# Two gate groups of tile 0 trade places with the transposes of tile 1's second block

**Profile.** One profiled execution on the slowest core, in us unless ns is written; L12 is line 12 of the kernel. 1 busy time (PEld: TensorE's weight loads), 2 busy tenths in 40 slices (PEclk: granted clock), 3 DMA queues, 4 the chain that ended last, 5 costly groups with the idle time before them and its releaser, 6 DMA issues.

```text
span 280.5 us, 5092 instructions; the slowest of 8 cores (276.9 to 280.5 us)
## 1 busy us (share of the span) xinstructions
PE 254.2 (91%) x1639; PEld 119.7 (43%) x1639; DVE 157.7 (56%) x236; ACT 166.7 (59%) x282; POOL 84.0 (30%) x84
## 2 busy tenths in 40 slices
PE   4349859989896999999999999999999999999995
PEld 1245424543342484455355445443533444333342
DVE  1562463349558773427978984235557434178852
ACT  3435797979798855287768443335876633465410
POOL 0610000015788685000135581000235740004110
PEclk9999988999999999999999998899999999999999
DMA  6999999391003999600440113025513740045133
GB/s 155 283 171 210 223 216 156 131 289 42 0 0 40 145 238 242 163 0 11 141 154 5 65 49 124 2 70 227 192 70 117 244 150 6 1 162 214 75 152 150
DMA packets 11450, 35.66 MB, mean 127 GB/s; under 512 B 2000, under 2 KB 2672, under 8 KB 11281
## 3 DMA queue, kind: packets, MB, share of 16 engines
q1 hardware_dynamic: 7871, 27.04, 28.3%
q0 software_dynamic: 3264, 8.00, 18.2%
q10 hardware_dynamic: 290, 0.30, 0.6%
HBM read 34.66 MB, written 11.21 MB: 163 GB/s over the span
## 4 chain that ended last, share of the span: by engine, by line
PE 72%; DVE 7%; ACT 5%; issue 5%; DMA 4%; POOL 4%; SPq 0%; DVEq 0%; ACTq 0%; POOLq 0%
PE B L692 37%; PE B L770 16%; DMA xb<-xh 4%; PE B L687 3%; PE BS L724 3%; PE B L652 3%; PE BDEN L740 3%; POOL pta L1161 2%; PE BPV L744 2%; DVE hn L972 2%; POOL ptb L1161 1%; PE B L673 1%; PE B L702 1%; DVE dT L1014 1%; PE B L714 1%
## 5 line engine op out<-in xcount | busy, mean ns | idle before, releaser
L692 PE MATMUL B<-hT,win 128*128 128x512 bf16 x544 | 129.2, 385 | 0.9 <-DVE hT L979 0.5
L692 PEld LDWEIGHTS B<-hT,win 128*128 128x128 bf16 x544 | 52.0, 99 | 63.3 <-issue 8.8
L770 PE MATMUL B<-wout,mixT 128*128 128x512 bf16 x256 | 60.5, 380 | 0.0
L1172 POOL TENSOR_TENSOR mixT<-rden,sga 128x512 bf16<-128x512 f32 x16 | 22.3, 1396 | 105.2 <-DVE rden L1055 105.2
L1041 DVE TENSOR_TENSOR PT<-PT,cstf 128x1024 bf16<-128x1024 bf16 x32 | 26.9, 841 | 24.1 <-ACT PT L936 24.1
L936 ACT ACTIVATE PT<-BS 128x1024 bf16<-128x1024 f32 x32 | 32.7, 1021 | 10.9 <-PE BPV L744 8.7
L1161 POOL TENSOR_TENSOR pta<-uT 128x527 f32<-128x527 f32 x16 | 18.6, 1164 | 67.0 <-ACT uT L899 46.8
L770 PEld LDWEIGHTS B<-wout,mixT 128*128 128x128 bf16 x256 | 23.7, 98 | 29.7 <-issue 4.4
L972 DVE SCALAR_TENSOR_TENSOR hn<-xb,st,nwb_s 128x1024 bf16<-128x1024 f32 x16 | 21.4, 1338 | 9.6 <-ACT st L871 8.6
L652 PE MATMUL B<-cstf,hn 128*128 128x128 bf16 (+1 forms) x144 | 12.6, 240 | 9.9 <-DVE hn L972 9.7
L1074 DVE TENSOR_TENSOR ysb<-B,xr 128x512 f32<-128x512 f32 x24 | 16.4, 685 | 9.1 <-PE B L770 8.7
(11 more groups left out here) (123 smaller groups left out, 285.7 us busy)
## 6 DMA issues: line engine op xcount, KB each, us to landing
xb<-xh SPq DMA_DIRECT2D x16, 512.0 KB, 9.5
y<-ysb SPq DMA_DIRECT2D x15, 512.0 KB, 2.9
xr<-xh SPq DMA_DIRECT2D x12, 512.0 KB, 4.4
win<-w_in POOLq DMA_DIRECT2D x9, 512.0 KB, 24.2
wout<-w_out POOLq DMA_DIRECT2D x8, 256.0 KB, 11.2
nks<-ck SPq DMA_DIRECT2D x3, 256.0 KB, 4.8
nvs<-cv SPq DMA_DIRECT2D x3, 256.0 KB, 4.8
ysb<-xh SPq DMA_DIRECT2D x1, 512.0 KB, 12.7
```

What stands on the lines that cost most here:

```text
L692: ins = h.matmul(bank[:, 0:T], win[:, j, k, :], H[:, k, 0:T], start=(k == 0), stop=(k == 7))
L770: ins = h.matmul(bank[:], mixT[src % 2][:, m, b * 128:(b + 1) * 128], wout[:, m, nh * 512:(nh + 1) * 512], start=(m == 0), stop=(m == 7))
L1172: h.tensor_tensor(out=mixT[t % 2][:, 0:4, b * 128:(b + 1) * 128], in0=rden[:].rearrange("p (c q) -> p c q", c=4), in1=sga[:, :, b * 128:(b ...
```

**Old kernel.**

| | us |
|---|---|
| median of 3 runs | 282.89 |
| lowest and highest | 282.79, 300.69 |
| the profiled execution, slowest core (core 1), span | 280.5 |
| spans of the 8 cores | 276.9 to 280.5 |
| PE busy | 254.2 (91%) |
| ACT busy | 166.7 (59%) |
| DVE busy | 157.7 (56%) |

**Reference program.**

```python
z = rms(x, norm_w) @ w_in            # 1024 -> q 512 | k 128 | v 128 | g_a 512 | u 512 | g_p 512
a = window_attention(rms(q), rms(k), v, sinks)      # window 128, blocks of 128 queries
p = (trailing_means(u; 2, 4, 8, 16) - u) @ w_pool * pool_scale
y = x + concat(a * silu(g_a), p * silu(g_p)) @ w_out
```

**Modification.** Two planned landing times are lowered: that of the fourth piece of `w_in` asked for (gate groups 0 and 1) from 35.6 to 30.4, and that of the fifth (gate groups 2 and 3) from 36.5 to 34.7. No instruction is added, removed or resized by hand; the plan's order around them changes, on TensorE and on the engines that read its results.

```diff
 WORDER = [0, 3, 4, 5, 6, 1, 8, 2, 7]
-LANDED = [9.9, 13.7, 27.9, 35.6, 36.5, 41.5, 42.8, 43.2, 43.3]
+LANDED = [9.9, 13.7, 27.9, 30.4, 34.7, 41.5, 42.8, 43.2, 43.3]
```

**Forecast.** TensorE was taken to bound most of the kernel, but from 36 to 60 us to be idle or fed by ScalarE. ScalarE's 2.56 - 1.37 = +1.2 us set the loss: 282.9 + 1.3 = 284.2 us, range 281.3 to 286.2.

**Effect.** Run time went up by 1.1%.

| | before | after |
|---|---|---|
| median, us | 283.51 (4 runs) | 286.23 (4 runs, 285.71 to 286.76) |
| ratio to before | | 1.0112 (95% interval 1.0077 to 1.0148) |
| span of the profiled execution, slowest core | 280.5 | 285.1 (core 6) |
| spans of the 8 cores | 276.9 to 280.5 | 280.1 to 285.1 |

A forecast was written before the change was run, and what follows sets the result against it.

The forecast's parts named there:

- the 1.37 us of waiting that was to go: ScalarE ahead of its first SiLU: its 1.37 us wait for TensorE was to go.
- the slow matmuls behind the new wait: TensorE behind its waits at 47 to 53 us: the prediction gave no term for slower matmuls.
- TensorE starts the gate groups about 3 us earlier, 2.4 us of it idle time: TensorE from 38.2 us: gate groups about 3 us earlier, 2.4 us of it idle time, if the weights have landed.
- ScalarE makes one more round trip between tables, 2 x 1.28 us: ScalarE between SiLU and Ln/Exp: the new order adds two table loads of 1.28 us, 2.56 us in all.
- The net on ScalarE is 2.56 - 1.37 = 1.2 us: ScalarE by 52 us: added table loads less the wait that goes, +1.2 us, delaying tile 1's last transposes.
- The slowest core, core 1, would stay the one that counts: Across cores: those with less ScalarE idle time lose up to 2.5 us, but end earlier than the slowest.
- TensorE wait at 47 to 53 us: TensorE loses its early gain in waits at 47 to 53 us and goes on about 1.2 us later than before.

**Why the prediction was wrong.**

It said 284.2 us (281.3 to 286.2), 1.3 us slower; the kernel took 286.23 us, slower by 3.2 us by the ratio of 1.0112. The direction was right, and so was ScalarE's part in it; the size was not. The main cause is ScalarE's new order: with it put back alone, and TensorE's new order kept, the kernel took 282.04 us, ratio 0.9985 (0.996 to 1.001). Two terms of the sum failed: the 1.37 us of waiting that was to go was anything from 0 to 1.37 us by core and did not all go, and the slow matmuls behind the new wait stood at nothing.

The stretch in question runs from about 36 to 57 us. TensorE there has the gate groups of tile 0 (eight 128x512 matmuls each, read out by ScalarE with SiLU), the transposes of tile 1's four blocks of rows, which need statistics that ScalarE makes with Ln and Exp, and the first score matmuls.

- **TensorE starts the gate groups about 3 us earlier, 2.4 us of it idle time.** Wrong by about half. On core 1 they start at 38.03 us instead of 41.29, and the weights had landed, but 1.6 of these 3.3 us are there because this core came to the stretch earlier in the run after. Counted from the transposes of tile 1's first block, the first gate matmul comes after 2.0 to 2.15 us instead of 3.3 to 3.7. A norm matmul still stands ahead of it and still waits 1.16 us for ScalarE; of the 2.4 us only 0.70 went. It is worth nothing measurable, as the run with only TensorE's new order shows (ratio 0.9985); on cores without a fall of the clock it even makes the stretch longer, 17.0 us instead of 16.2.
- **ScalarE makes one more round trip between tables, 2 x 1.28 us.** Right: 284 instructions for 282, each load 1.28 us, busy time 169.4 us for 166.7. The Trainium skill ("ScalarE: Activation LUTs", section "What ACT_TABLE_LOAD costs") gives about 1.28 us for the load, which these rows show, and adds a drain of about 1.38 us to each switch; here the next operation starts within 0.02 us of the load's end and the load within 0.1 us of the last operation's, so by this trace a switch costs 1.3 us.
- **The net on ScalarE is 2.56 - 1.37 = 1.2 us.** This step failed. The 1.37 us that ScalarE waited for TensorE ahead of its first SiLU was one core's, and came from TensorE running at half clock there: on the six cores with such a fall this wait was 0.7 to 1.4 us, on the two without one it was nothing. Nor did it go: it is 0.26 us on six cores of the changed kernel and 1.5 and 1.7 on the two where the clock fell at 37 to 42 us. On the two cores that had no fall before, the fourth block's transposes came 12.8 us behind the first's; after the change it is 15.9 us on six cores: 3.1 us later. The parts are 2.56 us of loads, about 0.5 us for a third SiLU that now also stands ahead of the fourth block's rows, and the wait of 0.26 us for gate group 0, less some 0.3 us by which these statistics had been early in the kernel before. The median of the eight cores went from 14.05 to 15.89 us, by 1.8.
- **The slowest core, core 1, would stay the one that counts.** Wrong. It came to this stretch late, at 37.6 us against 35.0 to 36.2 on the others; in the run after, it came at 36.0 and core 6 was last. A sum over one core's slack does not carry over to the next run; the medians of the eight do.
- **Missing: TensorE's clock behind the wait.** The prediction had TensorE wait at 47 to 53 us, and priced only the wait. On seven of eight cores the granted clock fell behind 2.73 us without work to half, 1.2 of 2.4 GHz, and from the fourth block's transposes to the second pair of score matmuls it took 4.84 us instead of 3.21: 1.6 us that the sum did not have. With the wait filled by unused matmuls it took 3.23, and the kernel 283.78 us, ratio 1.0040 (1.0018 to 1.0062): about 2.0 of the 3.2 us hang on that idle time, give or take some 1.2. The 1.1 us that remain are close to the sum forecast by luck: the stretch is still 1.9 us longer there (19.2 us against 17.3), and fewer cores have a fall in it than in the kernel before. The kernel before has a fall of its own at 36 to 44 us on six of eight cores, and the changed one on two, so the change in part moved a fall; but after it six cores also show one at 103 to 110 us that none showed before. "TensorE: Matmul & The Clock Gate" of the Trainium skill, section "What's actually happening", tells of these two levels and of a throttled state that follows idle time; the trace agrees on seven cores, with 3.44 us for eight matmuls at half clock against 1.89, while the eighth had the same wait and kept its clock.

**What to carry to other kernels.**

Where a plan orders several engines at once, moving a step on one moves its readers on the others: count the ScalarE table loads and what stands between them before pricing what the fed engine gains. A wait on TensorE can have a second price: count the wait, and then the matmuls behind it at the lower clock (4.84 us instead of 3.23 here). An earlier start is worth counting only up to the next wait. Take the waits as the median of the cores, not from the one that happened to be last.

**What was not expected of the hardware.**

Eleven matmuls that nobody reads, 2.55 us of them in a wait that had been 2.73 us, made the kernel 2.0 us faster (1.0112 to 1.0040). What a fall of the granted clock costs the stretch it lies in differs from 0.2 to 1.7 us. Cores of the kernel before took 16.2 us for the stretch (from tile 1's first transposes to the second pair of score matmuls) without one and 17.1 to 17.5 with one; cores of the changed kernel with the wait filled 19.1 to 19.2 and 20.4 to 20.8; but with ScalarE's order put back it was 17.0 without and 17.2 with one. In that run the cores without a fall waited 1.4 to 1.6 us until a SiLU had read out a PSUM bank, and those with one waited 0.2 us or less: the slow matmuls took up the wait. Where other falls come, at 88 to 112 and at 169 to 184 us, differed between cores of one run and between kernels that run the same instructions there; no run here settles what sets it.
